# Hybrid encoder layer on eight cores: opening, lag products, state step and last stage rearranged, gate units moved between stages

**Profiler page.** The page is one execution under the profiler, slowest core; times in us unless marked ns, Lnnn a source line. Parts: engine busy times, 40 slices in busy tenths (PEclk is TensorE's granted clock), DMA queues, the critical chain, the costliest instruction groups (busy, mean ns, idle before and its releaser), DMA issues.

```text
span 663.9 us, 10563 instructions; the slowest of 8 cores (659.9 to 663.9 us)
## 1 busy us (share of the span) xinstructions
PE 530.3 (80%) x3808; PEld 332.7 (50%) x3808; DVE 459.5 (69%) x596; ACT 321.5 (48%) x406; POOL 85.4 (13%) x106
## 2 busy tenths in 40 slices
PE   0111883999995988987989999689999999999882
PEld 0001553685663555554656555346666666543331
DVE  2599980818998866999899998766444444446654
ACT  1533668204553458987899997931111011044232
POOL 3195010001000000111112102101002100000000
PEclk9999976969997989999999999789999999999997
DMA  8422385003963513221212221105522930026623
GB/s 212 127 79 67 130 182 128 1 2 48 168 138 48 119 56 51 32 34 16 33 17 33 33 41 20 20 9 155 125 41 36 154 75 22 33 96 253 220 113 111
DMA packets 26466, 54.43 MB, mean 82 GB/s; under 512 B 3792, under 2 KB 11120, under 8 KB 26416
## 3 DMA queue, kind: packets, MB, share of 16 engines
q0 software_dynamic: 10048, 17.35, 17.9%
q1 hardware_dynamic: 15648, 35.82, 17.2%
q10 hardware_dynamic: 720, 0.60, 0.4%
HBM read 57.43 MB, written 13.14 MB: 106 GB/s over the span
## 4 chain that ended last, share of the span: by engine, by line
PE 45%; DVE 25%; issue 15%; ACT 11%; DMA 3%; DVEq 1%; ACTq 0%
PE slot L601 22%; PE slot L741 9%; DVE R L1191 5%; PE slot L732 4%; PE slot L635 3%; DVE R L1230 3%; ACT ybz_w L919 3%; DMA glu_w<-s5c_h 3%; DVE R L1222 2%; DVE R L1213 2%; DVE R L1267 2%; DVE R L927 2%; PE slot L751 1%; DVE small L927 1%; PE slot L656 1%
## 5 line engine op out<-in xcount | busy, mean ns | idle before, releaser
L601 PE MATMUL slot<-hT,ring 128*128 128x352 bf16 x1536 | 251.9, 322 | 23.3 <-ACT R L903 7.9
L601 PEld LDWEIGHTS slot<-hT,ring 128*128 128x128 bf16 x1536 | 152.0, 100 | 113.9 <-issue 29.8
L1191 DVE SCALAR_TENSOR_TENSOR R<-slot,fvec,R 128x704 f32<-128x704 f32 (+1 forms) x72 | 67.8, 951 | 12.5 <-ACT R L866 4.8
L910 ACT ACTIVATE R<-slot 128x704 bf16<-128x704 f32 x24 | 18.2, 757 | 116.3 <-PE slot L601 116.3
L751 PE MATMUL slot<-R 128*128 128x512 bf16 (+1 forms) x272 | 60.8, 379 | 8.1 <-DVE R L1267 5.0
L635 PE MATMUL slot<-hT,ring 128*128 128x356 bf16 (+2 forms) x384 | 62.3, 316 | 0.4 <-DVE R L1191 0.4
L741 PE MATMUL slot<-ybz_w,ring 128*128 128x352 bf16 x384 | 61.2, 312 | 0.0
L616 PE MATMUL slot<-identp,R 128*128 128x128 bf16 (+1 forms) x136 | 11.9, 248 | 59.6 <-DVE R L950 59.5
L1292 POOL DMA_DIRECT2D ring<-w_in_h x40 | 21.3, 537 | 276.4 <-PE slot L601 151.9
L1250 DVE SCALAR_TENSOR_TENSOR R<-R,slot 128x352 f32<-128x352 bf16 x48 | 22.8, 517 | 38.4 <-PE slot L732 38.4
L635 PEld LDWEIGHTS slot<-hT,ring 128*128 128x128 bf16 x384 | 37.9, 99 | 21.6 <-issue 1.0
(11 more groups left out here) (175 smaller groups left out, 752.9 us busy)
## 6 DMA issues: line engine op xcount, KB each, us to landing
R<-x_all SPq DMA_DIRECT2D x25, 512.0 KB, 3.7
ring<-w_in_h POOLq DMA_DIRECT2D x40, 256.0 KB, 4.6
y_all<-R SPq DMA_DIRECT2D x9, 512.0 KB, 2.7
d_u<-R SPq DMA_DIRECT2D x3, 704.0 KB, 9.8
R<-d_u SPq DMA_DIRECT2D x24, 88.0 KB, 3.0
d_y<-R SPq DMA_DIRECT2D x3, 704.0 KB, 3.2
R<-d_y SPq DMA_DIRECT2D x24, 88.0 KB, 5.2
ring<-w_pb_h POOLq DMA_DIRECT2D x8, 256.0 KB, 3.7
```

The lines of the kernel that those rows point to most:

```text
L601: m = e.matmul(out[:, 512 * h:512 * h + HB], lhsT=w[:, kk, :], rhs=hT[:, kk, t0:t0 + HB], start=kk == 0, stop=kk == 7)
L1191: e.scalar_tensor_tensor(out=o, in0=tap_in(("ub", k, v), v, w), scalar=cw[w], in1=o, op0=ALU.mult, op1=ALU.add).then_inc(s_cv, 1)
```

**Timings so far.**

| what | us |
|---|---|
| time, median of 3 runs | 668.59 |
| span of the profiled execution, slowest core | 663.9 |
| spans of the 8 cores | 659.9 to 663.9 |
| TensorE busy / VectorE busy / ScalarE busy / GpSimd busy | 530.3 / 459.5 / 321.5 / 85.4 |
| 27 to 63 us: TensorE / VectorE / GpSimd busy | 5.83 / 34.23 / 28.18 |
| 112 to 181 us: TensorE / VectorE busy | 65.04 / 44.44 |
| 591 to 661 us: TensorE / VectorE busy | 52.62 / 40.49 |

**Reference program.**

```python
h = rmsnorm(x, ln_g)
u_a, z_a, u_b, z_b, g_a, g_b = split(h @ w_in)          # widths 512 512 1024 1024 1024 1024
# branch A: complex diagonal state space, 32 groups of 16 channels, 64 states each
dt = exp(log_dt); mag = exp(lam_re * dt); ang = lam_im * dt     # lb = mag * (cos, sin)
coef = (lb - 1) / lam                                            # complex
s = scan(lb, coef * (u_a @ b));  y_a = Re(s @ c) + u_a * d
y_a = gelu(y_a); y_a = y_a * sigmoid(y_a @ w_glu + b_glu)
p_a = (y_a * silu(z_a)) @ w_pa
# branch B: width-4 causal convolution, then the gated recurrence
xc = conv(u_b)
r = sigmoid(xc @ wa + ba); i = sigmoid(xc @ wx + bx)             # block-diagonal
a = exp(-8 * r * softplus(-lam))
h = a * h + sqrt(1 - a * a) * (i * xc)                           # linear scan over tokens
p_b = (h * silu(z_b)) @ w_pb
m = sigmoid(g_a) * p_a + sigmoid(g_b) * p_b
y = rmsnorm(x + m @ w_out, final_g)
```

**Change tried.** The opening: x gets 8 landing buffers in place of 4; the small parameter tables come in one transfer (`par_h`), and weights are asked for after the first two blocks of x. The output products `Cc2` move from GpSimd to VectorE, and a chain of 17 small operations (the softplus) moves from VectorE to GpSimd. The blocks to be normalised are placed elsewhere in VectorE's order. The lag products (`kv`) use a block-diagonal operand. The state step joins real and imaginary parts in one instruction. Side units: 5 in place of 13 `zb` units in the state stage, 19 in place of 11 in the periods; one `glu` unit moves into the first recurrence block. In the last stage the residual of block k+1 is placed ahead of the rest of block k.

```diff
-ZBS = 13
-ZCS = (0, 1, 1, 1, 1, 2, 2, 3, 0)
-GLU_Z = {(0, 2): (0, 0), (1, 2): (1, 0)}
+ZBS = 5
+ZCS = (0, 2, 2, 3, 3, 3, 3, 3, 0)
+GLU_Z = {(1, 2): (0, 0)}
...
# lag products, TensorE
                 for gp in range(16):
-                    for w in range(2):
-                        h = slice(64 * w, 64 * w + 64)
-                        o = psv[:, w, 16 * gp:16 * gp + 16]
-                        e.matmul(o, lhsT=Gz[0][h, gp, :, :]..., rhs=c2[h, 0, gp, :], start=True, stop=False)
-                        m = e.matmul(o, lhsT=Gz[1][h, gp, :, :]..., rhs=ncim[h, gp, :], start=False, stop=True)
+                    for r in range(2):
+                        m = e.matmul(psv[:, :, gp, :], lhsT=Gz[r][:, gp, :, :]..., rhs=cbd[:, r, gp, :], start=r == 0, stop=r == 1)
...
# opening, VectorE (shortened: the order of work)
+        norm(0); norm(1)
...
+        norm(2); norm(3)
...
+        norm(4); norm(5)
...
+        inputs(0)
+        norm(6); norm(7)
+        inputs(1)
+        norm(8); norm(9)
+        tt(CHT, bc_last(FRK8, NC), bc_mid(cvec, 16), ALU.mult)
...
+        norm(10); norm(11)
+        e.wait_ge(s_cl, 16)
+        outputs(0)
+        e.wait_ge(s_s, side["kv", 0, 0, 0] + 1)
+        e.tensor_tensor(out=Kv, in0=ss(("kv", 0, 0, 0))[:, 0:512], in1=dmask, op=ALU.add).then_inc(s_kv, 1)
+        norm(12); norm(13)
+        outputs(1)
+        norm(14); norm(15); norm(16)
...
# opening, GpSimd
-        for half in range(2):
-            for r, (cr, ci) in enumerate(...):
-                for q, pw, cc in ((QA, PWre, cr), (QB, PWim, ci)):
-                    c.put(c.ready().tensor_tensor(out=q, ...))
-                c.ready().tensor_tensor(out=Cc2[:, G, r, :], in0=flat(QA), in1=flat(QB), op=ALU.subtract)
+        e.wait_ge(s_zv, 1)
+        tt(zv, zv, xv, ALU.mult)
+        tt(z2, zv, zv, ALU.mult)
...
+        ts(clam, pv, -8.0, ALU.mult)
...
# state step, VectorE
-                    e.tensor_tensor(out=four(ZR), in0=psv[:, :, :, 0, :], in1=four(cc), op=ALU.mult)
-                    e.tensor_tensor(out=four(S1), in0=psv[:, :, :, 1, :], in1=four(cs), op=ALU.mult)
-                    e.tensor_tensor(out=four(ZI), in0=psv[:, :, :, 1, :], in1=four(cc), op=ALU.mult)
-                    e.tensor_tensor(out=four(S2), in0=psv[:, :, :, 0, :], in1=four(cs), op=ALU.mult).then_inc(s_zd, 1)
+                    e.tensor_tensor(out=ZP[:, :, cols], in0=psv, in1=both(CC[:, H, :]), op=ALU.mult)
+                    e.tensor_tensor(out=ZQ[:, :, cols], in0=psv, in1=both(CS[:, H, :]), op=ALU.mult).then_inc(s_zd, 1)
...
-                e.tensor_tensor(out=S2, in0=WI, in1=cs, op=ALU.mult)
-                e.tensor_tensor(out=S1, in0=WR, in1=cc, op=ALU.mult)
-                e.tensor_tensor(out=ZI, in0=WR, in1=cs, op=ALU.mult)
-                e.tensor_tensor(out=ZR, in0=WI, in1=cc, op=ALU.mult).then_inc(s_v, 1)
+                e.tensor_tensor(out=ZP, in0=ZW, in1=both(CC[:, G, :]), op=ALU.mult)
+                e.tensor_tensor(out=ZQ, in0=ZW, in1=both(CS[:, G, :]), op=ALU.mult).then_inc(s_v, 1)
...
# last stage, VectorE
             elif stage == "out":
+                if k == 0:
+                    e.wait_ge(s_fg, 16)
+                    residual(0)
+                if k + 1 < NBLK:
+                    residual(k + 1)
                 ...
-                e.wait_ge(s_f, front[key] + 1)
-                e.scalar_tensor_tensor(out=X, in0=fs(key)[0:m, :], scalar=0.5, in1=X, op0=ALU.mult, op1=ALU.add).then_inc(s_ra, 1)
                 e.wait_ge(s_sdB, k + 1)
```

More of the change, by code:

```diff
@@ L146, in plan @@
     for p in range(3):
+        if p == 1:
+            yield "sq", 2, 0
         yield "norm", p, 0
     yield "ua", 0, 0
-    yield "ua", 1, 0
+    yield "sq", 3, 0
+    for i in range(1, 4):
+        yield "ua", i, 0
+    yield "shin", 0, 0
+    yield "bct", 0, 0
+    yield "bct", 1, 0
     yield "norm", 3, 1
-    yield "ua", 2, 0
-    yield "ua", 3, 0
-    yield "shin", 0, 0
+    yield "sq", 4, 0
+    yield "bct", 2, 0
+    yield "bct", 3, 0
     yield "norm", 4, 1
+    yield "sq", 5, 0
+    yield "kv", 0, 0
     yield "norm", 5, 1
+    yield "sq", 6, 0
     yield "ua", 0, 1
+    yield "tab", 0, 0
     yield "ua", 1, 1
-    yield "norm", 6, 2
+    yield "tab", 1, 0
+    yield "sq", 7, 0
     yield "ua", 2, 1
+    yield "tab", 2, 0
     yield "ua", 3, 1
     yield "shin", 0, 1
+    yield "tab", 3, 0
+    yield "norm", 6, 2
+    yield "sq", 8, 0
+    yield "tab", 4, 0
     yield "norm", 7, 2
-    for q in range(4):
-        yield "bct", q, 0
+    yield "za", 0, 0
     yield "norm", 8, 2
     yield "z", 0, 0
[L167 to L171, removed]
     yield "ua", 0, 2
     yield "ua", 1, 2
-    for q in range(4):
-        yield "toep", q, 0
+    yield "z", 1, 0
     yield "ua", 2, 2
@@ L178, in plan @@
     yield "shin", 0, 2
+    yield "za", 1, 0
+    for q in range(4):
+        yield "toep", q, 0
+    yield "za", 2, 0
+    yield "y", 0, 0
+    yield "za", 3, 0
     yield "z", 0, 1
-    yield from zb_at("zb", 0, 2)
-    yield "y", 0, 0
+    yield "za", 0, 1
+    yield "za", 1, 1
     yield "y", 1, 0
     yield "shout", 0, 0
-    yield from zb_at("zb", 2, 4)
+    yield "za", 2, 1
     yield "z", 1, 1
[L186 to L189, removed]
+    yield "za", 3, 1
     yield "za", 0, 2
     yield "za", 1, 2
-    yield "glu", 0, 0
+    yield "y", 0, 1
     yield "za", 2, 2
+    yield "z", 0, 2
+    yield "za", 3, 2
+    yield from zb_at("zb", 0, 2)
     yield "y", 1, 1
     yield "shout", 0, 1
-    yield "za", 3, 2
+    yield from zb_at("zb", 2, 3)
     yield "z", 1, 2
-    yield from zb_at("zb", 9, 11)
-    yield "glu", 1, 0
-    yield from zb_at("zb", 11, ZBS)
+    yield from zb_at("zb", 3, ZBS)
+    yield "glu", 0, 0
+    yield "ub", 0, 0
     yield "y", 0, 2
-    yield "ub", 0, 0
     yield "ub", 0, 1
@@ L205, in plan @@
     yield "shout", 0, 2
+    yield "glu", 1, 0
     yield "ub", 0, 2
@@ L232, in tables @@
 def tables():
-    front, side, ring = {}, {}, []
+    front, side, ring, nth, seen = {}, {}, [], {}, {}
     nf = ns = 0
     for stage, k, u in plan():
+        nth[stage, k, u] = seen[stage] = seen.get(stage, 0) + 1
         if stage in FRONT:
@@ L250, in tables @@
             ns += 1
-    return front, side, ring
+    return front, side, ring, nth
 def build_program():
@@ L333, in build_program @@
     T_off = A.off
-    ZR, ZI, WR, WI, S1, S2 = (A.take([128, 8, NC]) for _ in range(6))
+    ZP, ZQ, ZW = (A.take([128, 2, 8 * NC]) for _ in range(3))
     Sp = [[A.take([128, 8, NC], BF16) for _ in range(2)] for _ in range(2)]
@@ L359, in build_program @@
     junkB = ybz_w[:, 0:512].bitcast(BF16)
-    xt = [R[:, 2816 + 1024 * i:2816 + 1024 * i + 1024] for i in range(4)]
+    xt = [R[:, off + 1024 * i:off + 1024 * i + 1024] for off in (2816, T_end) for i in range(4)]
     ln = wab_w
@@ L371, in build_program @@
     dmask = A.take([128, 512])
-    QA, QB = (gz_w[:, 1024 * i:1024 * i + 1024].rearrange("p (a b c) -> p a b c", a=8, b=8) for i in range(2))
-    Kv = TA.rearrange("p a b c -> p (a b c)")[:, 0:256].bitcast(BF16)
+    Kv = A.take([128, 512], BF16)
     A = Arena(R[:, T_off:T_end])
@@ L382, in build_program @@
     tb = A.take([128, 16, 16])
-    CHT = A.take([128, 16, NC])
+    CHT = R[:, K_off + 4096:K_off + 4096 + 16 * NC].rearrange("p (a b) -> p a b", b=NC)
     cNI, FRC, cHS = CS.bitcast(I32), CC, CC
     A = Arena(small)
-    prm = A.take([128, 3, 16])
-    kvec = A.take([128, NK])
-    cvec = A.take([128, NC])
     dt_, are, angt, nr, t1, t2, den, cre, cim, FRK8 = (A.take([128, 16]) for _ in range(10))
     yv, av, xv, zv, z2, pv = (A.take([128, 8]) for _ in range(6))
+    P = Arena(par)
+    prm = P.take([128, 3, 16])
+    kvec = P.take([128, NK])
+    cvec = P.take([128, NC])
+    fvec = P.take([128, NFV])
     lam_re, lam_im, logdt = prm[:, 0, :], prm[:, 1, :], prm[:, 2, :]
-    ncim = sb("ncim", [128, 16, 16])
-    tmpR, tmpI = small[:, 0:40].rearrange("p (a b) -> p a b", b=5), small[:, 40:80].rearrange("p (a b) -> p a b", b=5)
-    front, side, wl = tables()
+    tmp = small[:, 0:80].rearrange("p (r a b) -> p r a b", r=2, b=5)
+    front, side, wl, nth = tables()
     place = {key: n for n, key in enumerate(wl)}
@@ L483, in build_program @@
         elif stage == "za":
-            fdone.append((s_za, 4 * u + k + 1))
+            fdone.append((s_za, nth[stage, k, u]))
         elif stage == "zb":
@@ L528, in sp @@
         e.dma_start(out=ln, in_=ln_h).then_inc(s_ln, 16)
-        for b in range(2, NBLK):
+        for b in range(2, 6):
+            xload(b)
+        e.wait_ge(s_xl[3], 16)
+        for b in range(6, NBLK):
             xload(b)
@@ L802, in act @@
                     e.copy(out=hT[:, :, r0:r0 + 64], in_=psv[:, 0, :, 0:64]).then_inc(s_hT, 1)
[L803 to L816, removed]
+            elif stage == "sq":
+                squares(k)
+            elif stage == "tab" and k == 0:
+                e.wait_ge(s_ch, 1)
+                e.activation(out=CS, in_=FRC, func=AF.Sin, scale=TWO_PI).then_inc(s_hs2, 1)
```

(119 more changed lines are left out.)

215 lines of the change are left out of this document (92 added, 123 removed).

**Estimate beforehand.** Four different limits in turn: VectorE's order and waits, TensorE in the rounds' way and the recurrence, a serial VectorE and ScalarE chain last. -19 - 21 + 12 - 12 = -40 us, plus half of some 12 us more, gave 622 us, between 606 and 640.

**Effect.** Change in run time: -4.4%.

The changed kernel takes 636.78, 639.68 and 640.93 us against 668.58 to 669.04 us; the ratio is 0.9563 (95% interval 0.9531 to 0.9595), 29.2 us less. (One further run of each kernel, with one or both dies at a lower clock, is left out of the ratio.) The profiled execution has a span of 635.2 us where the kernel before had 663.9, so 28.7 us of the gain can be looked for in the two traces.

The account below looks back on a forecast made before the run.

Parts of the forecast that it names:

- three gains: Opening, six state rounds and last stage: forecast to gain 19, 21 and 12 us.
- the loss: Recurrence: TensorE becomes the limit with the added units, and the stage grows by about 12 us.
- the allowance for more gain: Opening and rounds: both VectorE idle times closing fully would bring some 12 us more; half of it was counted.
- The opening: forecast -19 us: Before the first state round: VectorE undisturbed, starting some 8 us earlier; first round at about 97 us, 19 us gained.
- The second part: Opening: the transposes come in the middle of VectorE's work; part of the 19 us gain.
- The rounds: forecast -21 us: Six state rounds: eight gate units fewer and fewer instructions; 120 us becomes about 96 to 100, 21 us gained.
- The recurrence: forecast +12 us: Recurrence: eight gate units and one glu unit bring TensorE to about 173 us in 171; about 12 us lost.
- The last stage: forecast -12 us: Last stage: TensorE's 3.47 us a block replaces a serial chain of 4.40; 12 us gained over 13 blocks.
- The merge: forecast 0: Merge stage: claimed not to change.
- The way to a slower kernel that was named: Opening gains nothing and crowded periods eat the gains of rounds and last stage: about 673 us; chance of slower 0.04.
- crowded periods: Recurrence: periods with 3 side units, costing 5 us each in the slower case.

**Why the prediction was right in direction and range, and where it missed.**

The measured 639.4 us (29.2 us less, ratio 0.9563) lies just inside the range of 606 to 640 us and 17 us above the forecast of 622. The direction, the stages in which time is gained, the stage in which it is given back and the stage that does not move came out as told. One of the three gains was too large in the forecast and two too small, the loss was half of what was measured, and the allowance for more gain did not come.

**The main cause of the outcome.** VectorE's six state rounds, 119.8 us before, now take 93.0 us: behind the start of the first none of them waits for TensorE, where the second had waited 16.93 us and three others 5.7 us together, and VectorE has 5.1 us less work in them (87.33 against 92.47 us busy). The last stage adds 14.2 us and the opening 11.8 us; the recurrence takes 24.1 us back. The order of the work matters by itself and not only its amount: with seven gate units of the first branch put back in one block behind the first round (and two units of the first projection behind the second), the kernel took 12.9 us more, and the rounds 11.4 us, at equal work.

**The opening: forecast -19 us, measured -11.8.** The forecast said that VectorE is no longer disturbed by GpSimd and that the transposes come in the middle of its work. The first part held: one normalising instruction of 1024 elements had taken 3.09 us at 35.63 us in the kernel before, and two took 2.48 us at 39.80 us in the changed one. The second part is the step that failed. The two transfers that the transposes and lag products need had been placed behind the small operations that GpSimd had just been given (20 in the code, not 17 as the section on the change has it). The chain ran from 26.2 to 44.8 us and the identity was asked for at 44.77, the operand of the lag products behind it. TensorE waited 5.36 us for the first, ScalarE 6.44 us for the second, and VectorE behind ScalarE 7.61 us. With these transfers asked for ahead of the chain, and nothing else changed, that wait was 0.79 us, the lag products took 10.69 instead of 13.80 us, the first round started at 94.2 instead of 104.1 us and the kernel took 8.5 us less. The first round had been forecast at 97 us: without these late transfers it would have been met.

The chain was long because the disturbance had changed sides: a product of 8 elements on GpSimd took 0.20 us at 28.87 us and 1.14 us at 31.89 us, beside VectorE's products of 1024 elements, as VectorE's product of 16 elements had taken 1.72 us beside GpSimd's before. The Trainium skill, "SBUF — State Buffer", section "Who interferes with whom", says that a VectorE instruction with two inputs in SBUF contends with a GpSimd instruction that reads SBUF. By that rule the trace agrees in both directions, with the durations just told.

**The rounds: forecast -21 us, measured -26.8.** Too cautious in size, and the reason was half wrong. The forecast gave the gain to "eight gate units fewer in TensorE's way" and to fewer instructions. With these eight units put back alone, the rounds grew by only 7.0 us for their 19.2 us of work, since TensorE had been idle 15.8 of the 93.0 us and its granted clock in the rounds was 0.95 with them against 0.89 without. The forecast also took the second round's wait to stand behind four gate units and the lag products; the trace of the kernel before has eight gate units there (116.7 to 136.0 us) and then the lag products, to 147.4. The larger part of the gain is the order: gate units go in one or two at a time (11.4 us, with seven of them back in one block), and the lag products now lie ahead of the rounds. That second part is not shown alone: the second round's wait was 6.92 us with the block back and 16.93 us with block and lag products, in the kernel before. The joined instructions bring little: a first round took 14.85 us before (115.89 to 130.74) and 14.41 after (104.10 to 118.51), some 2.6 us over six.

**The recurrence: forecast +12 us, measured +24.1.** This is the term that was mis-sized. The forecast added 21.6 us to TensorE's 151.48 busy us in a stretch of 171 us, and let TensorE's 19.5 idle us take up part of it. That gives 173 us of work in 171, so the 12 us do not follow from it: how much of the idle time would be used was assumed. Hardly any of it was used. TensorE was idle 25.5 us in the 207.3 us of the stage before and 29.1 us in the 231.4 us after: its work grew by 20.5 us and its idle time by 3.6. TensorE waits at fixed points of each period for ScalarE and VectorE, and these units, put in a row at one place of the period, did not fill those waits; they delayed what stands behind them. VectorE's wait for the third window of the convolution's input shows it, 22.1 us in the changed kernel against 4.9 us with the eight units taken out again; whether units spread over the period would do better was not tried. With them out the stage fell by 19.2 us, and the kernel took 624.1 us: the move of the gate units by itself costs 15 us. The other 5 us were the moved glu unit: with it back as well, VectorE's wait for such units fell from 10.1 to 5.2 us and the stage took 206.0 us, but the rounds 5.5 us more, and the time, 625.2 us, was no different within its interval.

**The last stage: forecast -12 us, measured -14.2.** Right in mechanism. A serial chain of 4.40 us a block gave way to TensorE's 3.47 us; with the old order of the residuals alone the stage took 87.6 us again and the kernel 13.4 us more. The forecast counted 13 blocks and left out the four that come before the last merge unit, which took 15.0 us before (576.5 to 591.5) and 13.8 us after (562.0 to 575.8).

**The merge: forecast 0, measured 0** (133.5 us in both).

**The sum.** -19 - 21 + 12 - 12 = -40 was forecast, with a further 6.6 us for idle time that might close; -11.8 - 26.8 + 24.1 - 14.2 = -28.7 was measured. The misses of the first two and of the last term nearly cancel (+7.2, -5.8, -2.2), which is luck; the 12 us on the recurrence and the allowance, for which no term was worked out, make up the rest. So the direction rests on gains that were understood in part, and the time fell inside the range with 0.6 us to spare. The way to a slower kernel that was named, an opening that gains nothing and crowded periods at 5 us each, came true in its second half: the recurrence grew by 24 us, but it would have needed more than the 53 us that the three gains brought.

**What to carry to other kernels.**

When units of work are moved from one stage to another to fill an engine, compare the places, not the stages' totals: count the idle time that stands where the unit is put, and count what waits behind it. Here 19.2 us of work cost 7.0 us in a stage where TensorE had idle time at many places and 19.2 us in a stage with up to three units in one place. An engine's queue of instructions is also the queue of the transfers that it asks for: a request placed behind a chain of small operations is as late as the chain, so look at the issue time of every transfer that a critical unit needs.

**What the runs showed of the hardware that was not expected.**

The lag products were rebuilt from 128 records of matmuls with 64 rows to 64 records with 128 rows, and took no less time. Stretches inside them, before and after (columns as above):

```profile
139.00:147.00 8.00, 8.00 (x78) 8.00 (x78) 0.00 (x0) 0.00 (x0) 0.00 (x0) 0.50 0.01 2
```

```profile
62.00:75.00 13.00, 13.00 (x63) 13.00 (x63) 11.76 (x13) 3.93 (x6) 2.17 (x3) 0.50 0.70 204
```

In both the granted clock is 0.50, the 1.2 GHz level, although TensorE counts as busy throughout, and had run gate units from 116.7 to 136.0 us ahead of the first of them. At that level a record with 64 rows takes 8.00 / 78 = 0.10 us and one with 128 rows 13.00 / 63 = 0.21 us: half the instructions, twice the time of each. The whole block took 11.6 us before and 13.8 us after, because the first 2.4 us of it before (135.9 to 138.3) still ran at a granted clock of 1.00, 45 records at 0.05 us. At equal level the rebuilding won nothing; that the block is out of VectorE's way is due to its new place. The place decides its clock as well: with the two transfers asked for earlier the new block began at a granted clock of 0.94 and took 10.69 us.

The Trainium skill, "TensorE: Matmul & The Clock Gate", section "What's actually happening", says that the granted clock takes only the two levels of 1.2 and 2.4 GHz; the rows agree, with 0.50 inside the lag products and 1.00 at their start in the kernel before; a value between them, as 0.94, is the mean of a stretch that holds both. Why the clock stayed low beside a busy TensorE was not tried.
